# Conditioning weights stored partition by partition: longer rows for the same bytes

## The chip, the cores and the metric

The program runs on the 8 cores of one Trainium2 chip. Each core computes one of the 8 sequences of the batch with its own copy of the weights, and the cores exchange nothing. The time of a run is the device time of its slowest core, in microseconds.

## The reference, cut to what matters

Two layers are applied to an x of 2048 tokens by 1024 features. A conditioning vector c of 1024 elements makes six modulation vectors of 1024 per layer; everything else in the layer uses them.

```python
mod = jax.nn.silu(c) @ w_ada + b_ada            # (1024) @ (1024, 6144), once per layer
sh1, sc1, gt1, sh2, sc2, gt2 = jnp.split(mod, 6, axis=-1)
h = rms_norm(x, g_mix) * (1 + sc1) + sh1        # then one projection, two attentions, gates
x = x + gt1 * (mixed @ w_out)
h = rms_norm(x, g_mlp) * (1 + sc2) + sh2
x = x + gt2 * (square(relu(h @ w_up)) @ w_down)
```

The result of the projection is split into queries, keys and values of a sliding-window attention (names ending in a) and of a block-sparse one (ending in b), and into two gates.

## The kernel before, in words

Everything in the kernel is an item of one list that `make_plan` writes; each engine walks the list and executes its own part of an item, with semaphores between the engines. So the order of every queue is fixed by hand.

The conditioning product is made as columns: the 6144 outputs are 48 blocks of 128, and a block is 8 matmuls with a weight of 128x128 and one moving column (`silc`). The weights of a block lie in HBM as 128 partitions by 1024 float32, so one row of a block is 4 KB. GpSimd (POOL) issues the transfers and they convert to bf16 on the way, so that 4 KB read become 2 KB written. Sizes in the profile are those on the written side.

Layer 0 treats its first 16 blocks (shift and scale of the first norm) apart, because nothing can be projected before they are known. `first_ada_load` (L1382) brings them in four groups `d_fa0` to `d_fa3` of four blocks each: blocks 2i and 2i+1 (shift) and 8+2i and 9+2i (scale). Each group is two transfers of 512 KB, and the group's semaphore reaches 32 when both have landed. The weight `kb` (`load`, L1367, 1 MB written, rows of 16 KB in HBM) is issued between the third and the fourth group. The weight `qa` (also 1 MB) is the next item of POOL's queue that loads; it waits for the semaphore of the third group.

Meanwhile SyncE (SP) issues, in its own queue, the small inputs, the positions `pos` (L1442, 128 rows of 2 KB read with a leading dimension of 4), the vectors `vecs` and `sinks`, and the four 512 KB tiles of the first 512 tokens of x (L1449, rows of 4 KB). From `pos` the rotary table is computed on VectorE and ScalarE (item `rope`), written to HBM (L1452) and read back per sequence stage as `cs` (L1463, leading dimension of 4 again). After the first `cs` load SP waits for the fourth group of conditioning weights before it loads the next four tiles of x (L1459).

ScalarE squares the four x tiles as they land (L1054), POOL makes 1/rms, VectorE scales (L1199), TensorE transposes (L809). Then TensorE alternates: conditioning matmuls of groups 0 to 2 (`first_ada`, L820), the first three key projections for the parts of h that these make possible (`first_k`, L833), then group 3 and the rest of the same projections. From there a loop of 52 projection tiles runs (L873 the projection, L879 and L883 its norm and rotation), four sequence stages of 13.

The other 32 blocks of layer 0 come during that loop in 16 pairs (`ada_load`, L1390) into three slots, and their matmuls (`ada`, L847) stand at fixed places of the loop. A pair is one transfer of 512 KB. The 48 blocks of layer 1 come one at a time (256 KB each, two slots) during the MLP of layer 0. A refill is issued when TensorE has read the slot.

Of the kernel before, what the change touches and what calls it, by code (L numbers as in the profile page):

```python
# [15 lines left out]
L = 2  # L16
# [23 lines left out]
ADA_RING = (KV + 20480, TR + 3296)  # L40
# [82 lines left out]
def make_plan():  # L123
# [10 lines left out]
    def add(k, **kw):  # L134
        it = Item(k, **kw)
        P.append(it)
        return it
# [153 lines left out]
        add('first_k', c=i, t=early)  # L291
    first_scale(3)
    add('first_k', c=3, t=early)
    add('w_load', l=0, w='qa', free=('d_fa2', 32))

    for l in range(L):

# [27 lines left out]
        for t in range(NQ + 3):  # L325
            if 3 <= t:
                q = items[t - 3]
                n = base_qk + t - 3
# [331 lines left out]
def build_program():  # L660
# [10 lines left out]
    sink_d = din("sinks", [L, 8])  # L671
    cb_d = din("cb", [128, 640])
    cf_d = din("cf", [128, 4])
    ada_d = din("w_ada", [L, 48, 128, 1024])
    kva_d = din("w_kva", [L, 128, 2048])
    w4_d = din("w_kvq", [L, 4, 128, 4096])
    gw_d = din("w_gate", [L, 4, 128, 4096])
# [9 lines left out]
    with ExitStack() as st:  # L687
# [111 lines left out]
        def _(e):  # L799
            for it in plan:  # L800
# [10 lines left out]
                elif it.k == 'first_ada':  # L811

                    if it.c == 0:
                        e.wait_ge(sem['silu'], 1)
                    e.wait_ge(sem['d_fa%d' % it.c], 32)
                    need(e, it.t)
                    o, w = ps(it.t.b, 4), bf(ADA_FIRST[it.c], 4, 8, 128)
                    for c in range(4):
# [544 lines left out]
        @block.gpsimd  # L1363
        def _(e):
            def load(w, l):
                n = 2048 if w == 'kva' else 4096
                e.dma_start(out=bf(WOFF[w], n), in_=WSRC[w](l)).then_inc(sem['d_' + w], 16)  # L1367

            for it in plan:
                if it.k == 'init':  # L1370
                    e.dma_start(out=bf(TR, 640), in_=cb_d).then_inc(sem['d_cb'], 16)
                elif it.k == 'ones':
                    e.wait_ge(sem[it.free[0]], it.free[1])
                    e.memset(V[:, :, :, 64:65], 1.0).then_inc(sem['ones'], 1)
                elif it.k == 'first_ada_load':

                    for i in range(4):
                        if i == 3:
                            load('kb', 0)
                        a = ada_d[0, 0:16].rearrange('(v i c) p n -> i p v c n', v=2, i=4)[i]  # L1380
                        for v in range(2):
                            e.dma_start(out=bf(ADA_FIRST[i] + v * 4096, 2, 1024), in_=a[:, v]).then_inc(sem['d_fa%d' % i], 16)  # L1382
                elif it.k == 'w_load':
                    e.wait_ge(sem[it.free[0]], it.free[1])
                    load(it.w, it.l)
                elif it.k == 'ada_load':
                    if it.free is not None:
                        e.wait_ge(sem[it.free[0]], it.free[1])
                    slot, wd = it.m % ADA_SLOTS[it.l], ADA_W[it.l]
                    e.dma_start(out=bf(ADA_RING[it.l] + slot * wd * 2048, wd, 1024), in_=ada_d[it.l, it.c:it.c + wd].rearrange(  # L1390
                        'c p n -> p c n')).then_inc(sem['d_ada%d_%d' % (it.l, slot)], 16)
                elif it.k == 'mlp_load':
                    h, q = it.g % 2, it.p % 2
                    e.wait_ge(sem[it.free[0]], it.free[1])
                    if it.p < 2:
                        e.dma_start(out=bf(RW + h * 32768 + q * 8192, 4096), in_=up_d[it.l, it.g, q]).then_inc(
                            sem['d_up%d%d' % (h, q)], 16)
                    else:
                        e.dma_start(out=bf(RW + h * 32768 + 16384 + q * 8192, 4096), in_=dn_d[it.l, it.g, q]).then_inc(
                            sem['d_dn%d%d' % (h, q)], 16)  # L1400
                elif it.k == 'nrs':
                    c = slice(it.s * 4 + it.half * 2, it.s * 4 + it.half * 2 + 2)
                    e.wait_ge(sem['ss'], it.n * 2 + 2)
                    if it.n == 0:
                        e.wait_ge(sem['d_cf'], 16)
                    e.tensor_scalar(out=vtmp[:, c], in0=ss[:, c], scalar1=1.0 / D, scalar2=EPS, op0=ALU.mult,
                                    op1=ALU.add).then_inc(sem['vt'], 1)
                    e.wait_ge(sem['vt'], it.n + 1)
                    e.tensor_tensor(out=rstd[:, c], in0=vtmp[:, c], in1=negh, op=ALU.pow).then_inc(sem['rstd'], 1)
                elif it.k == 'nxp':  # L1410
                    e.wait_ge(sem['rstd'], it.n // 2 + 1)
                    if it.free is not None:
                        e.wait_ge(sem[it.free[0]], it.free[1])
                    c, o = it.s * 4 + it.tq, slice(it.half * 512, it.half * 512 + 512)
                    ins = e.tensor_scalar(out=xn[:, it.tq, o], in0=xt(it.s, it.tq)[:, o], scalar1=rstd[:, c:c + 1], scalar2=None,
                                          op0=ALU.mult)
                    if it.half:
                        ins.then_inc(sem['xnp'], 1)
                elif it.k == 'qk3':
                    sq_, xn_, r_, t_ = qkset(it.n)  # L1420
                    e.wait_ge(sem['xnq'], it.n + 1)
                    e.wait_ge(sem['d_csl%d' % (it.s % 2)], 16 * (2 * it.l + it.s // 2 + 1))
                    if it.n >= 4:
                        e.wait_ge(sem['qkd'], it.n - 3)
                    e.tensor_tensor(out=t_, in0=xn_, in1=cs(it.s)[:, 0], op=ALU.mult).then_inc(sem['tq'], 1)  # L1425
                elif it.k in ('cout', 'down'):
                    e.wait_ge(sem['ytmp'], it.n + 1)
                    if it.k == 'cout':
                        e.wait_ge(sem['d_xr%d_%d' % (it.s, it.tq)], 16 * (it.l + 1))
                    xh = xt(it.s, it.tq)[:, it.hf * 512:(it.hf + 1) * 512]  # L1430
                    if it.k == 'down':
                        e.wait_ge(sem['xadd'], it.n - 8)
                    e.tensor_tensor(out=xh, in0=xh, in1=yt(it.n), op=ALU.add).then_inc(sem['xadd'], 1)  # L1433
# [3 lines left out]
        def _(e):  # L1437
            for it in plan:
# [13 lines left out]
                    e.dma_start(out=cs_d, in_=csq.rearrange('p a b -> p (a b)')).then_inc(sem['d_cst'], 16)  # L1452
                    e.wait_ge(sem['d_cst'], 16)
                elif it.k in ('x1_load', 'x23_load'):
                    for s, name, v in (((1, 'd_fa3', 32),) if it.k == 'x1_load' else ((2, 'd_qb', 16), (3, 'd_kva', 16))):
                        e.wait_ge(sem[name], v)
                        for tq in range(4):
                            t = s * 4 + tq
                            e.dma_start(out=xt(s, tq), in_=x_d[t * 128:(t + 1) * 128]).then_inc(sem['d_x%d_%d' % (s, tq)], 16)  # L1459
# [68 lines left out]
    return np.ascontiguousarray(w.reshape(n, r // 128, 128, c).transpose(0, 2, 1, 3)).reshape(n, 128, (r // 128) * c)  # L1528


def _in_maps(x, c, positions, rms_mix, rms_mlp, b_ada, q_norm_swa, k_norm_swa, q_norm_moba, k_norm_moba,
             swa_sinks, w_ada, w_in, w_o_swa, w_o_moba, w_out, w_up, w_down):
    cb, cf = _host_consts()
# [2 lines left out]
    for l in range(L):  # L1536
# [10 lines left out]
    stack = lambda ws: np.stack([_tiled(w) for w in ws], axis=1)  # L1547
    shared = dict(
        vecs=vecs, sinks=np.ascontiguousarray(swa_sinks), cb=cb, cf=cf,
        w_ada=stack([w_ada[:, :, i * 128:(i + 1) * 128] for i in range(48)]),  # L1550
        w_kva=_tiled(w_in[:, :, 512:768]),
        w_kvq=stack([w_in[:, :, 1280:1792], w_in[:, :, 1792:2304], w_in[:, :, 0:512][:, :, perm], w_in[:, :, 768:1280]]),
        w_gate=stack([w_in[:, :, 2304 + i * 512:2304 + (i + 1) * 512] for i in range(4)]),
# [24 lines left out]
```

## Time and profile before

| what | value |
|---|---|
| median of 3 runs | 2154.31 us (2153.89 to 2156.17) |
| the profiled execution, its own time | 2150.06 us |
| its span on the slowest core, core 0 | 2148.3 us |
| spans of the other cores | 2133.7 to 2147.5 us |
| TensorE matmul busy | 1957.6 us, 91% of the span |
| VectorE, ScalarE, GpSimd busy | 1035.3, 845.5, 688.1 us |
| moved by DMA on core 0 | 136.94 MB, of it 85.11 MB by POOL's queue |

The span goes from the first to the last instruction of a core. Busy time counts an engine's instructions, and issuing a transfer is not counted. In the rows below, q0 is the queue of transfers that POOL issues and q1 that of SP's; their packets are rows of a transfer and, per transfer, 16 completions. L numbers are lines of the kernel. DMA names stand for destination and source, so SB<-w_ada is a load of conditioning weights.

### The profile page before, as it was taken

To read this page: it belongs to the slowest core of one execution; us is meant where nothing else is said; L and a number is where in the kernel's file an instruction comes from. 1 tells how busy PE (TensorE), PEld (TensorE's weight loads), DVE (VectorE), ACT (ScalarE), POOL (GpSimd) and SP (SyncE) were. 2 spreads that over 40 slices of the span, in tenths; PEclk is the share of its full clock that TensorE was granted. 3 is DMA by queue.
4 is the path that set the end of the run, shared out by engine and by line. 5 is a ranking of instruction groups with operands and counts; after the bars stand their busy time and mean duration, and the time that the engine had idled before them with its cause. 6 is when DMAs were issued, how large, how long until landed. Compare 5 with 4: busy or idle time off the path is not lost.

```text
span 2148.3 us, 42139 instructions; the slowest of 8 cores (2133.7 to 2148.3 us)
## 1 busy us (share of the span) xinstructions
PE 1957.6 (91%) x12902; PEld 946.2 (44%) x13132; DVE 1035.3 (48%) x1870; ACT 845.5 (39%) x1277; POOL 688.1 (32%) x657
## 2 busy tenths in 40 slices
PE   1787898999999999999999898899999999999997
PEld 1233454444444444444443345444544444444443
DVE  2466765433255334343557876543325543333433
ACT  2555445566644111111245654556664411111110
POOL 1566300101024444444445540010102433334334
PEclk9898999999999999999999999999999999999999
DMA  9674650110034534434662035011003331313112
GB/s 174 178 91 76 89 102 4 38 40 2 2 79 109 89 58 77 64 68 76 109 123 67 24 53 106 2 41 40 2 2 79 89 59 20 60 20 58 22 69 89
DMA packets 40434, 136.94 MB, mean 64 GB/s; under 512 B 8356, under 2 KB 8484, under 8 KB 33060
## 3 DMA queue, kind: packets, MB, share of 16 engines
q0 software_dynamic: 21936, 85.11, 24.2%
q1 hardware_dynamic: 18292, 49.13, 7.3%
q8 instruction: 124, 2.03, 0.4%
q14 instruction: 82, 0.67, 0.1%
HBM read 202.00 MB, written 17.32 MB: 102 GB/s over the span
## 4 chain that ended last, share of the span: by engine, by line
PE 79%; issue 6%; DVE 5%; DMA 5%; POOL 2%; ACT 2%; DVEq 0%; another core or an unknown queue 0%; POOLq 0%; ACTq 0%; SPq 0%
PE PS L1016 20%; PE PS L1008 20%; PE PS L981 10%; PE PS L989 5%; PE PS L998 5%; PE PS L947 4%; PE PS L873 3%; PE PS L925 3%; PE PS L921 2%; PE PS L893 2%; DMA SB<-w_kvq 2%; DMA SB<-cs 2%; PE PS L860 1%; DVE SB L1234 1%; DVE SB L1222 1%
## 5 line engine op out<-in xcount | busy, mean ns | idle before, releaser
L1433 POOL TENSOR_TENSOR SB<-SB 128x512 f32<-128x512 f32 x320 | 407.5, 1274 | 1088.1 <-DVE SB L1353 1087.9
L1016 PE MATMUL PS<-SB 128*128 128x512 bf16 x2004 | 478.2, 379 | 4.4 <-DVE SB L1359 1.8
L1008 PE MATMUL PS<-SB 128*128 128x512 bf16 x2001 | 476.4, 379 | 2.8
L1116 ACT ACTIVATE SB<-PS 128x512 f32<-128x512 f32 x256 | 152.7, 597 | 672.8 <-PE PS L1008 672.8
L1103 ACT ACTIVATE SB<-PS 128x1024 bf16<-128x1024 f32 (+3 forms) x382 | 329.4, 914 | 163.7 <-PE PS L925 106.6
L1359 DVE SCALAR_TENSOR_TENSOR SB<-PS,SB 128x512 bf16<-128x512 f32 x256 | 176.9, 691 | 408.9 <-ACT SB L1116 408.9
L1016 PEld LDWEIGHTS PS<-SB 128*128 128x128 bf16 x2048 | 199.8, 98 | 244.5 <-issue 4.7
L1353 DVE TENSOR_TENSOR SB<-PS,SB 128x512 f32<-128x512 f32 x320 | 220.7, 690 | 173.2 <-PE PS L1016 110.4
L1008 PEld LDWEIGHTS PS<-SB 128*128 128x128 bf16 x2048 | 196.3, 98 | 229.2 <-issue 0.2
L981 PE MATMUL PS<-SB 128*128 128x512 bf16 x1002 | 238.3, 379 | 11.3 <-DVE SB L1343 4.8
L873 PE MATMUL PS<-SB 128*128 128x512 bf16 x793 | 215.3, 394 | 19.1 <-DVE SB L1222 7.7
L1343 DVE SCALAR_TENSOR_TENSOR SB<-SB,PS 128x512 f32<-128x512 f32 x128 | 87.7, 685 | 262.7 <-PE PS L989 261.2
L981 PEld LDWEIGHTS PS<-SB 128*128 128x128 bf16 x1024 | 96.6, 98 | 132.6 <-issue 22.4
L1425 POOL TENSOR_TENSOR SB<-SB 128x512 f32<-128x512 bf16 x104 | 121.0, 1165 | 90.5 <-DVE SB L1222 85.1
L1109 ACT ACTIVATE SB<-PS 128x512 f32<-128x512 f32 x128 | 76.5, 597 | 177.1 <-PE PS L981 162.1
L989 PE MATMUL PS<-SB 128*128 128x512 bf16 x458 | 120.5, 380 | 8.3 <-issue 7.8
L947 PEld LDWEIGHTS PS<-SB 128*128 128x128 bf16 x2672 | 105.0, 97 | 49.0 <-issue 18.7
L873 PEld LDWEIGHTS PS<-SB 128*128 128x128 bf16 x808 | 78.6, 100 | 108.4 <-issue 35.8
L947 PE MATMUL PS<-SB 128*128 128x65 bf16 x2672 | 115.8, 193 | 10.2 <-DVE SB L1275 6.0
L998 PE MATMUL PS<-SB 128*128 128x512 bf16 x488 | 117.5, 391 | 6.2 <-DVE SB L1347 3.0
L1086 ACT ACTIVATE SB<-PS,SB 128x512 f32<-128x512 f32 x104 | 71.6, 689 | 113.6 <-PE PS L879 108.5
L925 PE MATMUL PS<-SB 64*128 64x512 bf16 (+3 forms) x640 | 103.9, 346 | 3.4 <-ACT SB L1103 2.5
(106 smaller groups left out, 1629.5 us busy)
## 6 DMA issues: line engine op xcount, KB each, us to landing
SB<-x SPq DMA_DIRECT2D x32, 512.0 KB, 6.9
SB<-w_up POOLq DMA_DIRECT2D x16, 1024.0 KB, 8.4
SB<-w_down POOLq DMA_DIRECT2D x16, 1024.0 KB, 8.4
SB<-w_ada POOLq DMA_DIRECT2D x24, 512.0 KB, 11.6
SB<-w_ada POOLq DMA_DIRECT2D x48, 256.0 KB, 4.3
SB<-w_kvq POOLq DMA_DIRECT2D x8, 1024.0 KB, 15.6
SB<-w_gate POOLq DMA_DIRECT2D x8, 1024.0 KB, 9.4
xsp<-SB SPq DMA_DIRECT2D x16, 512.0 KB, 3.4
```

Of the source, the lines that this page charges most:

```text
L873: ins = e.matmul(ps(it.t.b, 512), w[:, k, it.p * 128:it.p * 128 + 128], h[:, k], start=k == 0, stop=k == 7)
L925: ins = e.matmul(ps(b + hf, 512)[:, q0:512], kT[r, p, ks], A[r, 4 + p, q0:512], start=not s_['bias'], stop=True)
L947: ins = e.matmul(ps(4 + b, 260)[:, j * 65:(j + 1) * 65], p_[:, b, j * 128:(j + 1) * 128], V[:, c, hd], start=s_['first'] and j == 0, stop= ...
L981: ins = e.matmul(ps(it.t.b, 512), w[:, k, jc:jc + 128], h[:, k], start=k == 0, stop=k == 7)
L989: ins = e.matmul(ps(it.t.b, 512), w[:, k, it.j * 128:(it.j + 1) * 128], A[:, 4 * it.gi + k], start=k == 0, stop=k == 3)
L998: ins = e.matmul(ps(it.t.b, 512), m[:, k, it.tq * 128:(it.tq + 1) * 128], w[:, k], start=k == 0, stop=k == 7)
L1008: ins = e.matmul(ps(it.t.b, 512), w[:, k, fc:fc + 128], h[:, k], start=k == 0, stop=k == 7)
L1016: ins = e.matmul(ps(it.t.b, 512), u[:, f, it.tq * 128:(it.tq + 1) * 128], w[:, f], start=f == 0, stop=f == 7)
L1103: e.activation(out=Pb(s_['n'])[:, :, q0:512], in_=ps(s_['t'].b, 2, 512)[:, :, q0:512], func=AF.Exp, scale=SCALE).then_inc(sem['pexp'], 1)
L1353: e.tensor_tensor(out=yt(it.n), in0=ps(it.t.b, 512), in1=G[:, it.hf * 512:(it.hf + 1) * 512], op=ALU.mult).then_inc(sem['ytmp'], 1)
L1359: e.scalar_tensor_tensor(out=ub(it.ub)[:, it.f], in0=ps(it.t.b, 512), scalar=0.0, in1=sqb(it.n), op0=ALU.is_gt, op1=ALU.mult).then_inc(sem ...
L1433: e.tensor_tensor(out=xh, in0=xh, in1=yt(it.n), op=ALU.add).then_inc(sem['xadd'], 1)
```

## The change

The host stores the conditioning weights of a layer as 128 partitions by 48 x 1024 elements, so all blocks of one partition lie side by side (192 KB). In layer 0 the first 16 blocks are put in the order of the four groups. A group is then one transfer whose rows are 16 KB in HBM (four blocks); a pair is one transfer with rows of 8 KB; the single blocks of layer 1 still have rows of 4 KB, now 192 KB apart from partition to partition. The four groups' semaphores reach 16 in place of 32, and the places that wait for them follow. Bytes, slots, matmuls and the order of all items stay.

```diff
-    add('w_load', l=0, w='qa', free=('d_fa2', 32))
+    add('w_load', l=0, w='qa', free=('d_fa2', 16))
...
-    ada_d = din("w_ada", [L, 48, 128, 1024])
+    ada_d = din("w_ada", [L, 128, 48 * 1024])
...
-                    e.wait_ge(sem['d_fa%d' % it.c], 32)
+                    e.wait_ge(sem['d_fa%d' % it.c], 16)
...
-                        a = ada_d[0, 0:16].rearrange('(v i c) p n -> i p v c n', v=2, i=4)[i]
-                        for v in range(2):
-                            e.dma_start(out=bf(ADA_FIRST[i] + v * 4096, 2, 1024), in_=a[:, v]).then_inc(sem['d_fa%d' % i], 16)
+                        e.dma_start(out=bf(ADA_FIRST[i], 4096), in_=ada_d[0, :, 4096 * i:4096 * i + 4096]).then_inc(
+                            sem['d_fa%d' % i], 16)
...
-                    e.dma_start(out=bf(ADA_RING[it.l] + slot * wd * 2048, wd, 1024), in_=ada_d[it.l, it.c:it.c + wd].rearrange(
-                        'c p n -> p c n')).then_inc(sem['d_ada%d_%d' % (it.l, slot)], 16)
+                    e.dma_start(out=bf(ADA_RING[it.l] + slot * wd * 2048, wd * 1024), in_=ada_d[it.l, :, it.c * 1024:(it.c + wd) * 1024]).then_inc(sem['d_ada%d_%d' % (it.l, slot)], 16)
...
-                    for s, name, v in (((1, 'd_fa3', 32),) if it.k == 'x1_load' else ((2, 'd_qb', 16), (3, 'd_kva', 16))):
+                    for s, name, v in (((1, 'd_fa3', 16),) if it.k == 'x1_load' else ((2, 'd_qb', 16), (3, 'd_kva', 16))):
...
+def _conditioning(w):
+
+    cols = [list(range(48)) for l in range(L)]
+    cols[0][:16] = [c for i in range(4) for c in (2 * i, 2 * i + 1, 8 + 2 * i, 9 + 2 * i)]
+    rows = w.reshape(L, 8, 128, 48, 128).transpose(0, 2, 3, 1, 4)
+    return np.stack([np.ascontiguousarray(rows[l][:, cols[l]]).reshape(128, 48 * 1024) for l in range(L)])
```

## Rows read from the trace of the kernel before

**Rows 1.** Spans of the cores, with the mean granted TensorE clock.

```profile
core 0: 2148.3 us, clock 0.986
core 2: 2133.7 us, clock 0.987
core 7: 2147.5 us, clock 0.984
```

**Rows 2.** Stretches of core 0: busy of each engine, granted clock, DMA share, GB/s.

```profile
0.00:50.00 50.00, 4.81 (x80) 4.78 (x81) 9.84 (x20) 10.11 (x15) 9.50 (x19) 1.00 0.93 170
...
100.00:150.00 50.00, 39.49 (x268) 18.30 (x270) 34.04 (x57) 31.57 (x59) 40.89 (x39) 0.97 0.67 79
...
500.00:2140.00 1640.00, 1574.05 (x9778) 752.28 (x9954) 773.36 (x1355) 598.15 (x914) 541.07 (x509) 1.00 0.28 57
```

**Rows 3.** Timeline of core 0: start, duration, instruction, idle time before it and releaser.

```profile
17.74 0.43 DVE L1133 CAST SB<-SB 128x512 f32<-128x512 int32 x1 [16.29 <-DMA SB<-pos]
...
26.38 0.33 SPq L1452 DMA_DIRECT2D cs<-SB  x1
...
40.70 1.06 ACT L1054 ACTIVATE SB<-SB 128x1024 bf16<-128x1024 f32 x1 [2.00 <-DMA SB<-x]
...
43.38 0.58 SPq L1463 DMA_DIRECT2D SB<-cs  x1
...
44.71 3.57 PE L809 MATMUL PS<-SB 128*128 128x128 bf16 x32 [44.71 <-DVE SB L1199]
47.30 0.62 POOL L1367 DMA_DIRECT2D SB<-w_kvq  x1 [4.26 <-DMA SB<-w_ada]
...
53.42 5.47 PE L833 MATMUL PS<-SB 128*128 128x512 bf16 x17 [1.43 <-DMA SB<-w_kvq]
...
62.17 0.94 PE L820 MATMUL PS<-SB 128*128 128x1 bf16 x32 [3.28 <-DMA SB<-w_ada]
...
65.04 2.34 PE L833 MATMUL PS<-SB 128*128 128x512 bf16 x5 [1.93 <-ACT SB L1045]
...
70.57 2.35 POOL L1425 TENSOR_TENSOR SB<-SB 128x512 f32<-128x512 bf16 x2
```

**Rows 4.** Timeline of TensorE on core 7.

```profile
42.14 3.57 PE L809 MATMUL PS<-SB 128*128 128x128 bf16 x32 [42.14 <-DVE SB L1199]
...
62.34 0.99 PE L820 MATMUL PS<-SB 128*128 128x1 bf16 x32 [4.29 <-DMA SB<-w_ada]
```

**Rows 5.** DMA queues from 22 to 26 us: packets, MB, share of 16 engines.

```profile
q0 software_dynamic: 196, 0.38, 56.0%
q1 hardware_dynamic: 191, 0.67, 47.1%
```

**Rows 6.** DMA queues, 656 to 660, then 660 to 664 us; POOL's rows 16 KB.

```profile
q0 software_dynamic: 97, 0.67, 80.2%
q1 hardware_dynamic: 100, 0.35, 23.1%
...
q0 software_dynamic: 81, 0.66, 82.7%
q1 hardware_dynamic: 82, 0.33, 22.3%
```

**Rows 7.** The four x loads issued between 648 and 650 us.

```profile
L1480 SPq DMA_DIRECT2D SB<-x x4: 327/340/369, 648.2 to 650.0; - x4
...
DMA to landing us min/median/max: 4.9/8.7/17.2
```

**Rows 8.** DMA queues from 66 to 70 us, four x tiles almost alone.

```profile
q1 hardware_dynamic: 416, 1.51, 94.5%
q0 software_dynamic: 2, 0.01, 1.3%
```

**Rows 9.** Busy tenths of the 16 DMA engines, 172 to 200 us.

```profile
DMA  2222222100054999969994000000000000008799
```

**Rows 10.** Issues of L1390, min/median/max ns: pairs at 100 to 200 us, singles at 900 to 1000.

```profile
L1390 POOL DMA_DIRECT2D SB<-w_ada x13: 716/775/807, 101.7 to 195.9; - x13
...
L1390 POOL DMA_DIRECT2D SB<-w_ada x13: 571/571/571, 900.6 to 999.7; - x13
...
DMA to landing us min/median/max: 3.7/3.9/6.9
```

**Rows 11.** The chain that ended last on core 0, pieces from 120 to 219 us.

```profile
120.09 0.71 issue
...
127.32 0.36 POOL SB L1390
...
133.45 38.53 DMA SB<-cs
...
178.70 0.81 POOL SB L1390
...
182.20 0.78 POOL SB L1390
...
218.17 12.45 DMA SB<-w_ada
```

More of the change, by code:

```diff
@@ L1549, in _in_maps @@
         vecs=vecs, sinks=np.ascontiguousarray(swa_sinks), cb=cb, cf=cf,
-        w_ada=stack([w_ada[:, :, i * 128:(i + 1) * 128] for i in range(48)]),
+        w_ada=_conditioning(w_ada),
         w_kva=_tiled(w_in[:, :, 512:768]),
```

## The prediction

> **What bounds the kernel now.** I read the spans of the cores first. Core 0 ends at 2148.3 us, core 2 at 2133.7 [rows 1], although all compute the same. The stretches say where time is left: from 500 to 2140 us TensorE is busy 1574.05 of 1640 us, so nothing that a transfer does can give much there. In the first 50 us it is busy 4.81 us while the DMA engines are at 0.93 [rows 2]. So the change can act in two places: the start, which waits for transfers, and the projection loop from 100 to 230 us, where GpSimd is busy 40.89 of 50 us [rows 2] and issues the pairs.
>
> The timeline of the start shows two streams that race on the same DMA engines [rows 3]. SP's stream: pos landed at 17.7, the last x tile of the first stage at 40.7, and from it hangs the first transpose at 44.71. POOL's stream: the third group landed at 47.3 (qa is issued on it), kb at about 53, the fourth group at about 62. TensorE started at 44.71 because of x, then idled 1.43 us for kb and 3.28 us for the fourth group, and went on with L833 at 65.04. On core 7 the same idle is 4.29 us [rows 4]. So x set the beginning, and the fourth group held up the end by 3.3 to 4.7 us on core 0 (the second if the 1.43 us count too). That sum is all that an earlier landing of the conditioning weights can win at the start. If x becomes later by more than that, the start becomes longer.
>
> **How the two queues share.** From 22 to 26 us, 196 rows of POOL's queue went beside 191 of SP's [rows 5]: one to one, by rows and not by bytes (0.38 MB written, 0.76 read, against 0.67). From 656 to 664 us POOL's rows were the long ones (16 KB read) and SP's again 4 KB rows of x: 97 to 100 and 81 to 82 [rows 6]. Still one to one. The price of one row of each is 4 us x 16 / 196 = 0.33 us with short rows, and 8 us x 16 / 178 = 0.72 us with long ones. There the four x tiles landed after 4.9, 8.7 (median) and 17.2 us [rows 7]: long rows from POOL delay SP's stream.
>
> The Trainium skill ("DMA: Bandwidth & Descriptors", section "Queues, rings and completion order", with the packet size in "SWDGE vs HWDGE vs iDMA") has each engine go round the queues by packet, and a packet preferably not above 4096 bytes. By that rule a 16 KB row would take four turns and SP's stream would lose nothing. The long rows of 656 to 664 us speak against the splitting; what it would do is rival C.
>
> **The change part by part.**
>
> First loads. Eight transfers become four with rows four times as long. An engine's share of POOL's stream up to the fourth group falls from 128 short + 8 long (kb) rows to 32 + 8 = 40 long rows. qa, issued on the third group, now comes after 24 rows x 0.72 = 17 us plus the start, so near 22 to 25 us in place of 47.3, and puts 8 more long rows before SP's: 48.
>
> SP's stream on an engine: pos, then vecs (256 rows of 272 bytes, 16 per engine), sinks (8), x (32). pos has 128 rows. The cs load has the same leading dimension of 4 and kept the DMA engines at 2 tenths, so 3 or 4 of 16 [rows 9]. I take 32 rows of pos on each of four engines, 88 rows in all there, and 56 on the others.
>
> After, on those four: 48 long rows each beside one of SP's (32 of pos, 16 of vecs), 48 x 0.72 = 34.6 us. What is left, 8 sinks rows and 32 of x, runs alone: 416 rows of x in 4 us over 16 engines are 0.154 us each [rows 8], so 5 us. With a start at 3.6 us and some 1.5 us (an estimate: the difference between the last rows of a tile and its landing) the last x tile lands at 45. The same sum for before, 88 x 0.33 + 5.1, gives 34, and 40.7 was measured: short by 6.6, a factor of 1.2 on the part after the start. With that factor after is 53. Bounds from below: if qa did not get ahead, 40 x 0.72 + 5 + 5.1 = 39, no later than now. So the last x lands between 39 and 53; I take 48, between the two sums that include qa, since the alternation and qa's earlier issue follow from rows and only the factor is open. That is 7.3 us later than now.
>
> The rotary table hides behind it: pos lands at 3.6 + 32 x 0.72 = 27 to 31 in place of 17.7, its chain to the cs write took 8.6 us [rows 3], so 35 to 40, and ScalarE is free again before the last x. The cs write queues behind x (now 2.7 us from the last x to the cs load), the load then starts near 51 in place of 43.4 and has until 70.57 plus the delay, where POOL first needs it [rows 3]. It is the next thing to be late: were x at 53 and the load as slow as now (to about 62, 18.6 us), it would land at 74 and just touch that.
>
> Sum of the start: x later by 7.3, less the waits that vanish because kb and the fourth group now land before it (at 3.6 + 40 x 0.72 = 32 to 40). These are 3.3 to 4.7 on core 0, 4.3 on core 7; I take 4: **+3.3 us**. From below (x at 39) -3.3 to -4.7, since then all the waits go and nothing comes; from above (x at 53) +8 to +9.
>
> POOL's issues. The pairs cost 775 ns to issue, transfers with 128 rows 571 [rows 10]: 0.2 us less for each of 16 pairs, 3.2 in all, if POOL were always the bound. In the chain four pairs stand with their issue (127.32, 178.70, 182.20 and, as a piece without a name, 120.09) [rows 11]: **-0.8 us**. The first loads are issued 3 us sooner (four issues of about 0.6 in place of eight of 0.74), covered by the transfers themselves.
>
> Pairs in flight. Same bytes, half the rows. SP's rows beside them (the gates, cs at 133.45, 38.53 us in the chain [rows 11]) outnumber POOL's in the ring, so they end when the bytes end: 0. The last pair took 12.45 us and TensorE waited for it; I give nothing, bound -3.5 (the wait).
>
> Layer 1. Singles keep 4 KB rows, 192 KB apart. They land in 3.9 us (median) and are issued every 8.3 us (13 from 900.6 to 999.7) into two slots [rows 10], so twice 3.9 would still be covered. 0.
>
> Semaphore values: 0. Net +3.3 - 0.8 = **+2.5 us**. Against the profiled execution's own 2150.06 this is 2152.6. The median of the runs stands 4.25 above that execution, so 2154.31 + 2.5 = **2157 us**.
>
> **The rivals.** 0.2% is 4.3 us, about what a measurement of this kernel can tell from no change.
>
> A, the forecast: x last, at 45 to 50, net 0 to +4.3. Chance 0.46. 2154 to 2158.6.
>
> B, slower by more: SP's stream starves. It decides when the last x lands after about 50. Then the transposes start after 54 and the waits that vanish pay for less than half. For it: the factor 1.2, and cs behind x. Against it: long rows moved at 0.72 us for 20 KB, more per engine than short ones (8 KB in 0.33), so the bytes may be through earlier. At x = 53: +8.3 - 0.8 = 7.5, so 2162; with cs touching as well 2166. Chance 0.38.
>
> C, faster: SP's rows are not held up, because long rows are taken in parts or because fewer rows leave more bandwidth. x stays at 40.7 or before, the waits go: -3.3 to -4.7, pairs -0.8, at best the last pair -3.5. Price -4 to -9: 2145 to 2150. For it: only that the bytes are the same and rows fewer. Against it: [rows 6, 7]. Chance 0.12, most of it beyond 0.2%.
>
> D, the layout in HBM: rows that lay side by side are now 192 KB apart, and the singles land later than their slots allow, beyond about 12 us. Each would stop TensorE; two of these with 5 us each give +10, 2164. For it stands no row. Chance 0.04. The Trainium skill, same page, section "Latency and other measured facts", tells of lost rate at large power-of-two row pitches (207 GB/s at 512 KiB, 103 at 4 MiB, full 214); 192 KiB is none of these, and no run here shows it.
>
> **How the numbers follow.** Slower by over 0.2%: 0.37 of B and D's, and 0.03 of A's edge: 0.40. Faster: 0.11 of C. Within: 0.49. The likeliest case gives 2157 with a range of its own of 2154 to 2159. The range for 8 in 10 takes A, most of B and the near end of C: 2149 to 2165.
>
> **What would show it.** Right: L820 waits for no conditioning group any more; qa issued near 22 to 25 us; the last L1054 of the first stage starts near 48 and the first L809 near 52; L833's second part near 68; pairs issued in about 0.57 us. Queue counts one to one in the first 20 us with POOL's rows at 8 KB written. Wrong: x at or before 41 (C), or L809 after 56, or L1425 or L1231 waiting for cs near 70 (B). Waits of L847 in layer 1 would be D. If L809 comes at 52 and the end still moves elsewhere, the loop from 100 to 230 us has taken back or lost the rest, through cs or the last pair, and my zeros there fail.

## The result, and the profile after

The changed kernel takes 2164.09 us (median) against 2153.89 for the kernel before in the same session: ratio 1.0043 with a 95% interval of 1.003 to 1.0056. By the ratio, which leaves out the one slow run of nine that each kernel had, it is slower by about 9.3 us; the medians lie 10.2 apart. The forecast was 2157, with 2149 to 2165 as its range, so the result lies at the range's upper end. The direction and the place hold, three of its sizes do not, and one term is missing from it.

Spans of the changed kernel, which answer [rows 1]:

```profile
core 0: 2148.2 us, clock 0.989
core 1: 2156.6 us, clock 0.988
...
core 7: 2152.5 us, clock 0.987
```

Over the eight cores the mean span goes from 2141.4 to 2149.2 us, by +7.8. A single core is a poor witness: core 0 alone shows no change (2148.3 before). Where below a number is called a mean, it is the mean over the eight cores of the start of the same instruction in each core's timeline.

Stretches of core 0 (busy of PE, PEld, DVE, ACT, POOL, then granted clock, DMA share, GB/s), which answer [rows 2]:

```profile
0.00:50.00 50.00, 0.00 (x0) 0.00 (x0) 6.51 (x13) 3.62 (x4) 3.54 (x10) 1.00 0.84 158
...
500.00:2140.00 1640.00, 1572.82 (x9746) 751.66 (x9922) 773.32 (x1353) 596.01 (x912) 539.67 (x508) 1.00 0.29 57
```

From 500 us on TensorE is as busy as before (1572.82 against 1574.05 us). In the first 50 us it does nothing at all, where it had worked 4.81 us. Here is why, in the timeline of core 0 (start, duration, instruction, idle time before it and releaser), to be read beside [rows 3]:

```profile
40.36 0.43 DVE L1133 CAST SB<-SB 128x512 f32<-128x512 int32 x1 [38.90 <-DMA SB<-pos]
...
47.85 1.06 ACT L1036 ACTIVATE SB<-SB 128x1024 f32<-128x1024 f32 x1 [44.92 <-DVE SB L1156]
...
50.22 0.21 ACT L1039 ACTIVATE SB<-SB 128x16 f32<-128x16 f32 x1
...
51.75 1.06 ACT L1054 ACTIVATE SB<-SB 128x1024 bf16<-128x1024 f32 x1
...
55.47 1.06 ACT L1054 ACTIVATE SB<-SB 128x1024 bf16<-128x1024 f32 x1
...
57.79 1.03 POOL L1367 DMA_DIRECT2D SB<-w_kvq  x1
...
59.51 3.57 PE L809 MATMUL PS<-SB 128*128 128x128 bf16 x32 [59.51 <-DVE SB L1199]
66.76 5.52 PE L833 MATMUL PS<-SB 128*128 128x512 bf16 x17
72.12 0.94 PE L820 MATMUL PS<-SB 128*128 128x1 bf16 x32
74.83 1.24 PE L833 MATMUL PS<-SB 128*128 128x512 bf16 x5 [1.77 <-ACT SB L1045]
```

pos lands at 40.36 instead of 17.74. The rotary table's chain hangs on it: its last step on ScalarE (L1036) starts at 47.85. The four squares of x (L1054) then run one after another from 51.75 to 55.47, 1.24 us apart, and none of them names x as its releaser: x was there first. The transposes start at 59.51 instead of 44.71. After that TensorE waits for no conditioning group and not for kb, as forecast; L820 stands there without a wait, and so it does on core 7 [rows 4].

On core 1, the slowest, the same queue of transfers stops ScalarE at another place:

```profile
43.08 1.06 ACT L1036 ACTIVATE SB<-SB 128x1024 f32<-128x1024 f32 x1 [40.12 <-DVE SB L1156]
...
48.69 0.22 ACT L1039 ACTIVATE SB<-SB 128x16 f32<-128x16 f32 x1 [3.26 <-DMA SB<-sinks]
```

There the sinks are last. Six of eight cores wait for them, by 1.34 to 7.99 us; cores 0 and 4, where pos came last of all, do not. Loads behind pos in SP's queue land, on core 0, so (issue to landing; x issued from 4.2 to 7.7 us):

```profile
L1447 SPq DMA_DIRECT2D SB<-x x4: 572/763/1859, 4.2 to 7.7; - x4
...
DMA to landing us min/median/max: 44.7/45.1/45.6
```

So x lies between 49 and 53 us, at the upper end of the 39 to 53 of the forecast.

The queues of core 0 at 12 to 14, 20 to 24 and 28 to 32 us (packets, MB, share of 16 engines), to be set beside [rows 5, 6]:

```profile
q0 software_dynamic: 52, 0.32, 98.7%
q1 hardware_dynamic: 50, 0.03, 7.5%
...
q0 software_dynamic: 81, 0.66, 100.1%
q1 hardware_dynamic: 80, 0.04, 6.2%
...
q0 software_dynamic: 64, 0.51, 78.7%
q1 hardware_dynamic: 65, 0.16, 18.5%
```

One to one in each stretch, completions counted with the rows, although POOL's queue moves sixteen times the bytes of SP's in the middle one. From 5 to 9 us, with pos at the head of SP's queue, it is 80 to 19, about what one to one on four of the sixteen engines would give (20). The Trainium skill ("DMA: Bandwidth & Descriptors", section "Queues, rings and completion order") lets each engine go round its queues by packets and not by bytes; the counts agree as far as bytes have no weight, and the packet itself no run here shows.

The pairs (issue ns min/median/max), to be set beside [rows 10], on core 1:

```profile
L1389 POOL DMA_DIRECT2D SB<-w_ada x16: 535/604/637, 108.1 to 220.2; - x16
```

From 775 to 604 ns, 0.17 us less for each of 16 pairs.

### The profile page after: what moved, and what is told of

It reads as the page before. It is cut to its first block, busy times and chain, and to the rows that moved or that the text cites. A ratio compares the mean times of both kernels' runs of the same rounds, so it can differ in the third digit from the quotient of the medians.

```text
span 2156.6 us, 42365 instructions; the slowest of 8 cores (2142.6 to 2156.6 us)
## 1 busy us (share of the span) xinstructions
PE 1980.5 (92%) x13132; PEld 945.2 (44%) x13132; DVE 1035.9 (48%) x1870; ACT 844.8 (39%) x1277; POOL 681.5 (32%) x653
## 4 chain that ended last, share of the span: by engine, by line
PE 80%; DVE 6%; issue 5%; DMA 3%; ACT 2%; POOL 2%; DVEq 0%; another core or an unknown queue 0%; POOLq 0%; SPq 0%; ACTq 0%
PE PS L1016 20%; PE PS L1008 20%; PE PS L981 10%; PE PS L989 5%; PE PS L998 5%; PE PS L947 4%; PE PS L873 4%; PE PS L925 3%; PE PS L893 2%; PE PS L921 2%; DMA SB<-sinks 2%; DVE SB L1222 1%; DVE SB L1234 1%; DVE PS L1231 1%; PE PS L860 1%
## 5 line engine op out<-in xcount | busy, mean ns | idle before, releaser
L1008 PE MATMUL PS<-SB 128*128 128x512 bf16 x2048 | 485.2, 381 | 0.4 <-issue 0.3
L1016 PE MATMUL PS<-SB 128*128 128x512 bf16 x2048 | 482.9, 380 | 2.0 <-DVE SB L1359 1.8
L981 PE MATMUL PS<-SB 128*128 128x512 bf16 x1024 | 245.4, 383 | 8.7 <-DVE SB L1343 6.1
L873 PE MATMUL PS<-SB 128*128 128x512 bf16 x808 | 211.7, 386 | 12.4 <-ACT SB L1073 8.0
L1423 POOL TENSOR_TENSOR SB<-SB 128x512 f32<-128x512 bf16 x104 | 120.7, 1163 | 83.6 <-DVE SB L1222 81.7
L1109 ACT ACTIVATE SB<-PS 128x512 f32<-128x512 f32 x128 | 76.4, 597 | 180.3 <-PE PS L981 165.4
L989 PE MATMUL PS<-SB 128*128 128x512 bf16 x512 | 132.3, 381 | 0.2
L873 PEld LDWEIGHTS PS<-SB 128*128 128x128 bf16 x808 | 76.5, 98 | 106.5 <-issue 31.9
L998 PE MATMUL PS<-SB 128*128 128x512 bf16 x512 | 119.9, 388 | 3.1 <-DVE SB L1347 3.0
```

What stands on the lines that cost most here:

```text
L873: ins = e.matmul(ps(it.t.b, 512), w[:, k, it.p * 128:it.p * 128 + 128], h[:, k], start=k == 0, stop=k == 7)
L981: ins = e.matmul(ps(it.t.b, 512), w[:, k, jc:jc + 128], h[:, k], start=k == 0, stop=k == 7)
L989: ins = e.matmul(ps(it.t.b, 512), w[:, k, it.j * 128:(it.j + 1) * 128], A[:, 4 * it.gi + k], start=k == 0, stop=k == 3)
L998: ins = e.matmul(ps(it.t.b, 512), m[:, k, it.tq * 128:(it.tq + 1) * 128], w[:, k], start=k == 0, stop=k == 7)
L1008: ins = e.matmul(ps(it.t.b, 512), w[:, k, fc:fc + 128], h[:, k], start=k == 0, stop=k == 7)
L1016: ins = e.matmul(ps(it.t.b, 512), u[:, f, it.tq * 128:(it.tq + 1) * 128], w[:, f], start=f == 0, stop=f == 7)
```

## The experiments

One table carries most of them. Times are means over eight cores, in us: the start of pos's first conversion, of the fourth square of x, of the first transposes (L809), of the second part of L833, and of the first attention matmul (L911). In kernels with one more input the line numbers are higher by one. The diffs show the lines that matter; semaphore counts and host code that follow from them are left out.

| kernel | pos | 4th square | L809 | L833, 2nd | L911 | ratio to before [95%] |
|---|---|---|---|---|---|---|
| before | 17.8 | 38.0 | 42.0 | 63.1 | 247.6 | 1 |
| changed | 36.0 | 54.3 | 58.4 | 73.5 | 253.8 | 1.0043 [1.003, 1.0056] |
| only first loads long | 37.4 | 54.0 | 58.0 | 73.4 | 255.9 | 1.0048 [1.0035, 1.0061] |
| only pairs and singles changed | 17.7 | 37.7 | 41.7 | 62.9 | 245.1 | 0.9983 [0.9973, 0.9993] |
| changed, pos over 16 engines | 14.8 | 47.2 | 51.2 | 66.7 | 248.0 | 0.9999 [0.999, 1.0008] |
| changed, first rows of 8 KB | 29.2 | 54.6 | 58.6 | 74.1 | 255.8 | 1.0032 [1.0021, 1.0043] |
| before, pos over 16 engines | 11.6 | 31.8 | 35.8 | 58.4 | 243.2 | 0.9987 [0.9976, 0.9997] |
| changed, pos spread, x first | 14.9 | 46.1 | 50.1 | 65.4 | 246.0 | 0.9998 [0.9987, 1.001] |
| old first loads, new pairs, pos spread, x first | 11.6 | 25.2 | 29.3 | 58.6 | 242.0 | 0.997 [0.9961, 0.9979] |
| the same, cs spread | 11.7 | 25.3 | 29.3 | 54.2 | 236.2 | 0.9957 [0.9942, 0.9973] |

**Only the first loads long.** The four groups lie in a tensor of their own, one behind the other; pairs and singles are those of before.

```diff
-    ada_d = din("w_ada", [L, 128, 48 * 1024])
+    ada_d = din("w_ada", [L, 48, 128, 1024])
+    adaf_d = din("w_ada_first", [4, 128, 4096])
...
-                        e.dma_start(out=bf(ADA_FIRST[i], 4096), in_=ada_d[0, :, 4096 * i:4096 * i + 4096]).then_inc(
+                        e.dma_start(out=bf(ADA_FIRST[i], 4096), in_=adaf_d[i]).then_inc(
```

> Only the first loads change: four transfers with rows of 16 KB as in the changed kernel, but each group lies by itself in HBM with rows 16 KB apart; pairs and singles are those of before. Theory T (POOL's long rows go one to one with SP's rows and hold up pos, sinks and x): the start is that of the changed kernel, first transpose L809 at 57 to 60 us on all cores against 38 to 45 before, ratio to before 1.003 to 1.006. Theory U (the loss comes from rows 192 KB apart, or from the pairs and singles): L809 at 38 to 46, ratio 0.999 to 1.001.

The loss is all there: 1.0048, with the transposes at 58.0 against 58.4 us. Here the rows of a group lie one behind the other in HBM, 16 KB apart, so neither the 192 KB between them nor anything after the start made the loss. Rival D is out.

**Only the pairs and singles changed.** The counterpart: the first sixteen blocks as before, the rest as in the changed kernel.

```diff
-                        a = ada_d[0, 0:16].rearrange('(v i c) p n -> i p v c n', v=2, i=4)[i]
+                        a = adaf_d.rearrange('(v i c) p n -> i p v c n', v=2, i=4)[i]
...
-                    e.dma_start(out=bf(ADA_RING[it.l] + slot * wd * 2048, wd, 1024), in_=ada_d[it.l, it.c:it.c + wd].rearrange(
-                        'c p n -> p c n')).then_inc(sem['d_ada%d_%d' % (it.l, slot)], 16)
+                    e.dma_start(out=bf(ADA_RING[it.l] + slot * wd * 2048, wd * 1024), in_=ada_d[it.l, :, it.c * 1024:(it.c + wd) * 1024]).then_inc(sem['d_ada%d_%d' % (it.l, slot)], 16)
```

> The complement: the first loads are the eight transfers of before with rows of 4 KB, and the pairs (rows of 8 KB) and singles (rows 192 KB apart) are the new ones. Theory T: the start is that of before, L809 at 38 to 45, ratio 0.998 to 1.001, the gain at most the 0.2 us per pair that POOL saves. Theory U: ratio 1.003 or more, with waits of L847 for w_ada above the 0.6 to 7.2 us per core of before.

This half of the change is a gain, 0.9983, at the lower edge of what was expected. The start is that of before (41.7 and 62.9 us), the loop is 2.3 us shorter: L833's second part to L911 takes 182.2 us instead of 184.5. Between the changed kernel and the one before this in the table it is 180.3 against 182.5, 2.2 us. Twice the same term.

**pos over all engines, in the changed kernel.** The load of pos takes four rows of 512 positions and repeats each on 32 partitions, by an access pattern whose first dimension is 4. Four transfers of 32 partitions move the same bytes.

```diff
-                    e.dma_start(out=posi, in_=bass.AP(pos_d.tensor, 0, [[512, 4], [0, 32], [1, 512]])).then_inc(sem['d_pos'], 16)
+                    for q in range(4):
+                        e.dma_start(out=posi[32 * q:32 * q + 32], in_=bass.AP(pos_d.tensor, 512 * q, [[0, 32], [1, 512]])).then_inc(sem['d_pos'], 16)
...
-                    e.wait_ge(sem['d_pos'], 16)
+                    e.wait_ge(sem['d_pos'], 64)
```

> The changed kernel with pos loaded in four transfers of 32 partitions each in place of one with a leading dimension of 4. Theory V (a part of T: the 32 pos rows sit on four engines, each behind a long row, and the rotary table, sinks and the squares wait for them): pos lands at 10 to 14 us in place of 30 to 41, the squares of x start when x lands, L809 at 44 to 48, ratio 0.998 to 1.002. T without V (the other engines are as late): pos is early, x still lands at 49 to 53, L809 at 54 or later, ratio 1.002 or more.

The ratio is as expected, 0.9999. But pos spread helps the kernel before as well (below, 0.9987), and only like with like tells what is left of the loss. By the ratios it is 0.0012, which the two intervals do not separate from nothing; by the traces the first attention is still 4.8 us later (248.0 against 243.2) where it was 6.2, and the transposes 15.4 (51.2 against 35.8) where they were 16.4. So the pattern of pos adds to the loss but does not make it. How the start came out is only half as expected, as ScalarE on core 0 shows:

```profile
36.84 0.21 ACT L1039 ACTIVATE SB<-SB 128x16 f32<-128x16 f32 x1 [11.28 <-DMA SB<-sinks]
...
44.36 1.06 ACT L1054 ACTIVATE SB<-SB 128x1024 bf16<-128x1024 f32 x1 [6.01 <-DMA SB<-x]
...
48.23 1.06 ACT L1054 ACTIVATE SB<-SB 128x1024 bf16<-128x1024 f32 x1
```

pos is early now and ScalarE waits for the sinks, then for x itself. L809 comes at 51.2, not at 44 to 48. It is the same stream, one place further down.

**First rows of 8 KB.** Each group in two transfers, with half the row.

```diff
-                        e.dma_start(out=bf(ADA_FIRST[i], 4096), in_=ada_d[0, :, 4096 * i:4096 * i + 4096]).then_inc(
-                            sem['d_fa%d' % i], 16)
+                        for v in range(2):
+                            e.dma_start(out=bf(ADA_FIRST[i] + 4096 * v, 2048), in_=ada_d[0, :, 4096 * i + 2048 * v:4096 * i + 2048 * v + 2048]).then_inc(
+                                sem['d_fa%d' % i], 16)
```

> The changed kernel with each first group in two transfers of two blocks, so rows of 8 KB in the same layout (192 KB apart). Theory T: with half the length of POOL's rows the start lies between, pos at 22 to 28 us, L809 at 48 to 52, ratio 1.000 to 1.003. Theory U: as slow as the changed kernel, ratio 1.003 to 1.006, since the layout is the same.

A miss of theory T. pos does come late between the two (29.2), but the transposes start as late as in the changed kernel (58.6), and the ratio is 1.0032. These are the numbers of theory U, but its reason, the layout, does not hold for the long rows: with only the first loads long they lie 16 KB apart and lose as much. Rows of 8 KB that lie close together were not run. On core 0:

```profile
30.75 0.43 DVE L1133 CAST SB<-SB 128x512 f32<-128x512 int32 x1 [29.30 <-DMA SB<-pos]
...
47.16 1.06 ACT L1054 ACTIVATE SB<-SB 128x1024 bf16<-128x1024 f32 x1 [4.35 <-DMA SB<-x]
...
51.01 1.06 ACT L1054 ACTIVATE SB<-SB 128x1024 bf16<-128x1024 f32 x1 [2.70 <-DMA SB<-x]
```

Now x is what is late. Half the row does not halve the price of a turn (one row of each queue), and there are more turns. pos's 32 rows on an engine give a price, counted from the 3.6 us at which the prediction lets its sums begin: (17.8 - 3.6) / 32 = 0.44 us beside short rows, (29.2 - 3.6) / 32 = 0.80 beside 8 KB, (36.0 - 3.6) / 32 = 1.01 beside 16 KB. A fixed part is in these prices: with only 8 rows of pos on an engine, in the two kernels with pos spread, the same division gives 1.00 and 1.40. The x tiles in the next two runs check the first price and the third without it (0.44 and 0.98); 0.80 has no such check.

Before x's end stand 88 rows of SP's on the four engines that carry pos. With 16 KB, 40 of them are paid at 1.01 and 48 run alone at 0.154, the forecast's price [rows 8]; with 8 KB 64 rows and kb's 8 are paid at 0.80, and 16 run alone; with short rows all 88 are paid, at 0.44. That makes 48, 60 and 39 us, an estimate from these prices. For 8 KB it is some 10 us too high (the last square starts at 54.6), so it tells why the middle length is no middle course, and not how late x comes. Why, on core 0, the DMA share is under 0.1 after 48 us, while x is not all there, this run does not settle.

**pos over all engines, in the kernel before.** The same edit of pos and of its wait.

```diff
-                    e.dma_start(out=posi, in_=bass.AP(pos_d.tensor, 0, [[512, 4], [0, 32], [1, 512]])).then_inc(sem['d_pos'], 16)
+                    for q in range(4):
+                        e.dma_start(out=posi[32 * q:32 * q + 32], in_=bass.AP(pos_d.tensor, 512 * q, [[0, 32], [1, 512]])).then_inc(sem['d_pos'], 16)
```

> The kernel before with pos alone changed: four transfers of 32 partitions. If the 32 pos rows on four engines are what made those engines late also with short rows of POOL's, the last x tile lands 3 to 6 us sooner (before: 33.8 to 40.7 as the fourth square's start), the fourth group of conditioning weights by 55 to 58 in place of 57.8 to 62.3, ratio to before 0.997 to 0.999. If they were late for another reason, nothing moves, ratio 0.999 to 1.001.

As expected: L809 6.2 us earlier (35.8), L833's second part 4.7 us earlier, 0.9987. The access pattern of pos held the kernel before up as well; there a turn is cheap and it costs 6 us. The second and the fourth square of x wait for their tiles, on core 1:

```profile
24.05 1.06 ACT L1054 ACTIVATE SB<-SB 128x1024 bf16<-128x1024 f32 x1 [0.57 <-DMA SB<-x]
...
31.08 1.06 ACT L1054 ACTIVATE SB<-SB 128x1024 bf16<-128x1024 f32 x1 [2.53 <-DMA SB<-x]
```

Between them lie 16 rows of x on an engine, so a turn beside short rows costs 7.03 / 16 = 0.44 us. The Trainium skill ("DMA: Bandwidth & Descriptors", section "Why a DMA increments its semaphore by 16 and not by 1") has a transfer take as many engines, up to 16, as divide its slowest dimensions; with a first dimension of 4 that makes four engines. The landing, 17.8 against 11.6 us, agrees.

**x ahead of the small loads, in the changed kernel (f6 in what follows).** With pos spread as well, the four x tiles are issued before vecs and sinks, and the sinks' exponential moves to the first attention tile, which spares ScalarE a table load at the start.

```diff
+                    for tq in range(4):
+                        e.dma_start(out=xt(0, tq), in_=x_d[tq * 128:(tq + 1) * 128]).then_inc(sem['d_x0_%d' % tq], 16)
                     v0 = vec(0, 0, 68)
...
-                    e.activation(out=esink, in_=esink, func=AF.Exp).then_inc(sem['esk'], 1)
...
+                    if it.l == 0 and it.steps[0]['n'] == 0:
+                        e.wait_ge(sem['d_sink'], 16)
+                        e.activation(out=esink, in_=esink, func=AF.Exp).then_inc(sem['esk'], 1)
```

> The changed kernel with pos in four transfers and SP's x tiles issued before vecs and sinks; the exponential of the sinks is moved from the start to the first attention tile, so that ScalarE does not wait for sinks ahead of the squares. Theory T (a turn per row): vecs and sinks are 24 rows per engine and cost 24 turns behind long rows, near 20 us, though they are 2% of the bytes; without them ahead x lands by 32 to 38 us against 44 to 48 with pos spread alone, L809 at 36 to 42, ratio 0.994 to 0.998. Rival W (x waits for bytes, not for turns): x at 43 or later, L809 at 48 or later, ratio 0.999 to 1.001.

The start that the theory promised, 32 to 38 us, did not come: L809 at 50.1, the ratio 0.9998. The rival's numbers came: x is there when POOL's long rows are through. ScalarE on core 1:

```profile
24.51 1.06 ACT L1051 ACTIVATE SB<-SB 128x1024 bf16<-128x1024 f32 x1
...
30.46 1.06 ACT L1051 ACTIVATE SB<-SB 128x1024 bf16<-128x1024 f32 x1 [4.80 <-DMA SB<-x]
...
38.72 1.06 ACT L1051 ACTIVATE SB<-SB 128x1024 bf16<-128x1024 f32 x1 [7.11 <-DMA SB<-x]
...
46.12 1.06 ACT L1051 ACTIVATE SB<-SB 128x1024 bf16<-128x1024 f32 x1 [6.26 <-DMA SB<-x]
```

Each of the last three squares waits for its x tile, and they come 7.8 us apart ((46.12 - 30.46) / 2). A tile has 8 rows on an engine, so a turn costs 0.98 us. The queues of core 0 from 28 to 32 us show the turns:

```profile
q0 software_dynamic: 73, 0.47, 70.5%
q1 hardware_dynamic: 73, 0.23, 17.9%
```

x, with 8 rows of pos ahead of it, has 40 rows on an engine, and so have the four groups and kb: all of them are paired, wherever x stands. Theory T had priced the 24 rows of vecs and sinks as turns that go away; but with pos spread 24 of SP's 64 rows ran alone in any order. Whether x waits for turns or, as the rival has it, for bytes, this run does not tell; the next one does.

**The best of both (f7).** The kernel with only pairs and singles changed, with the edits of pos, of the order of x and of the sinks' exponential from above. Against the changed kernel:

```diff
-                        e.dma_start(out=bf(ADA_FIRST[i], 4096), in_=ada_d[0, :, 4096 * i:4096 * i + 4096]).then_inc(
-                            sem['d_fa%d' % i], 16)
+                        a = adaf_d.rearrange('(v i c) p n -> i p v c n', v=2, i=4)[i]
+                        for v in range(2):
+                            e.dma_start(out=bf(ADA_FIRST[i] + v * 4096, 2, 1024), in_=a[:, v]).then_inc(sem['d_fa%d' % i], 16)
```

> The first loads with rows of 4 KB as before, pairs and singles in the new layout, and SP's queue as in f6. Theory T: 40 rows of SP's per engine beside short rows of POOL's at 0.33 us are through by 18 to 22 us, L809 at 24 to 28; then the fourth group and kb set the end of the start, at 48 to 54 for the second part of the first projections against 60 to 65 before; ratio 0.993 to 0.996 and below f6. Rival: the order of the queues only moves the wait, since the bytes to the fourth group are the same; then as f6.

The fourth square starts at 25.2 and L809 at 29.3, 21 us sooner than in f6, beside the same bytes in shorter rows: x waits for turns and not for bytes. But TensorE then waits for POOL's stream. On core 0:

```profile
29.55 3.57 PE L810 MATMUL PS<-SB 128*128 128x128 bf16 x32 [29.55 <-DVE SB L1200]
...
45.06 5.67 PE L834 MATMUL PS<-SB 128*128 128x512 bf16 x18 [6.78 <-DMA SB<-w_kvq]
56.44 0.99 PE L821 MATMUL PS<-SB 128*128 128x1 bf16 x32 [5.71 <-DMA SB<-w_ada_first]
```

So L833's second part comes at 58.6, later than the 48 to 54 expected, and the ratio is 0.997, not 0.993 to 0.996. Of the 12.7 us won at the first transposes against the kernel before, 8.2 go into these waits.

**The same with cs spread.** Each load of the rotary table as four transfers of 32 partitions, like pos.

```diff
-                    e.dma_start(out=cs(it.s).rearrange('p a b -> p (a b)'), in_=bass.AP(
-                        cs_d.tensor, it.s * 32768, [[0, 4], [1024, 32], [1, 1024]])).then_inc(sem['d_csl%d' % (it.s % 2)], 16)
+                    for q in range(4):
+                        e.dma_start(out=cs(it.s)[32 * q:32 * q + 32].rearrange('p a b -> p (a b)'), in_=bass.AP(
+                            cs_d.tensor, it.s * 32768, [[1024, 32], [1, 1024]])).then_inc(sem['d_csl%d' % (it.s % 2)], 16)
```

> f7 with the cs loads in four transfers of 32 partitions each as well. If the cs loads hold up the projection loop because they run on four engines (before: L1231 waits for cs up to 5.8 us on a core), those waits go and the ratio is 0.001 to 0.003 below that of f7. If the loop gives such waits back elsewhere, as f7 within 0.001.

0.9957 [0.9942, 0.9973]: faster than the kernel before and the changed one. It is 0.0013 below f7, the size expected, but the two intervals overlap; the traces say more, with the first attention 5.8 us earlier than in f7. The way is not the expected one. In f7 the waits for cs had already gone, but for 1.9 us on core 7. What goes now is TensorE's wait for the fourth group, over the eight cores from 5.4 to 1.0 us on average. On core 0:

```profile
51.82 0.94 PE L821 MATMUL PS<-SB 128*128 128x1 bf16 x32 [0.78 <-DMA SB<-w_ada_first]
54.31 2.72 PE L834 MATMUL PS<-SB 128*128 128x512 bf16 x6 [1.55 <-ACT SB L1043]
```

5.71 us of wait have become 0.78. Only the cs load differs between the two runs; that it had stood beside rows of the fourth group on four engines is the reading that fits, and no row here names the engine.

## Why the prediction was right and where it was wrong

Its sum was +7.3 - 4 - 0.8 = +2.5 us. Its terms as measured, from the table:

- first transposes: +16.4 (42.0 to 58.4) where 7.3 was forecast
- waits of TensorE that vanish: -6.0 (L809 to L833's second part is 21.1 before, 15.1 after) where 4 was forecast
- TensorE's clock after these waits: -2.1, not forecast
- pairs: -2.2 where 0.8 was forecast

That is +6.1 at the first attention, and +6.2 was measured (247.6 to 253.8). The clock's term is checked by the kernel with only the first loads long: from L833's second part to L911 it takes 182.5 us against 184.5 before. Of the remaining 1.6 us up to the +7.8 of the mean span, nothing here says where they are; spans of single executions scatter by more than that.

**Right: the mechanism.** Rows alternate one to one whatever their length, SP's stream pays for it, and it is rival B that came, x after 50, and not the likeliest case. C is refuted by the counts and by the kernel with only the first loads long. The rival's price, +7.5 at x = 53, is close to the +7.8 of the mean span and to the +9.3 of the runs, but partly by luck: it is 12.3 for x less 4 and 0.8, and 16.4, 6.0, 2.1 and 2.2 were measured. Its terms were all too small, and the errors cancel in part.

**Wrong: "pos lands at 3.6 + 32 x 0.72 = 27 to 31", and so "ScalarE is free again before the last x".** It landed at 30.5 to 41.2 on the eight cores. The price of 0.72 us a pair was read where only four x tiles stood against POOL's rows [rows 6], and its 178 packets include completions: 1.33 MB in rows of 8192 bytes are 162 rows, so 0.79 us. (In the same way the 416 packets of [rows 8] are 369 rows by their 1.51 MB, 0.173 us each.) From 16 to 40 us core 0 of the changed kernel moved 3.39 MB in POOL's queue, 414 long rows, so 24 x 16 / 414 = 0.93 us as a mean over the engines, and the four with pos paid about 1.01. The start of the kernel before already held a warning [rows 3]: pos at 17.74 makes 0.44 us a row, not the 0.33 of the queue counts. The forecast's factor of 1.2 does not cover it: with it pos lands at 3.6 + 32 x 0.72 x 1.2 = 31.2, the upper end given. With 1.01 its own sum for x would have been 3.6 + 40 x 1.01 + 48 x 0.154 + 1.5 = 52.9, which is where x landed. With pos at 36 the rotary chain, the sinks and two table loads stand on ScalarE until 50, and four squares of 1.24 us follow. So the last square starts at 55.47 on core 0, 2 us or more behind x (7.7 + 45.6 = 53.3 at the latest): that part was not in the forecast at all.

**Wrong: "qa issued near 22 to 25 us".** It was issued at 57.79 on core 0. POOL's program has the 1/rms of the first four x tiles ahead of it, in two halves, whose first step (L1404) waits for the squares of SP's stream. On core 0 after:

```profile
4.32 0.58 POOL L1380 DMA_DIRECT2D SB<-w_ada  x1
54.38 0.19 POOL L1404 TENSOR_SCALAR SB<-SB 128x2 f32<-128x2 f32 x1 [49.47 <-ACT SB L1054]
...
57.79 1.03 POOL L1367 DMA_DIRECT2D SB<-w_kvq  x1
```

The same steps stood there before (L1406), and behind them qa's wait for the third group looked like the whole wait:

```profile
34.62 0.18 POOL L1406 TENSOR_SCALAR SB<-SB 128x2 f32<-128x2 f32 x1 [26.17 <-ACT SB L1054]
...
42.00 0.19 POOL L1406 TENSOR_SCALAR SB<-SB 128x2 f32<-128x2 f32 x1 [6.34 <-ACT SB L1054]
```

So 40 long rows stood ahead of SP's, not 48. This error and the price of a turn pull x opposite ways; without the first, the forecast would have been more wrong.

**Undersized: the waits that vanish.** kb's wait counts as well as the fourth group's, and the 4 us lie near the fourth group's alone (3.28 on core 0, 4.29 on core 7).

**Missed: the clock.** In the kernel before the second part of L833 follows a wait for the fourth group, and the granted clock is 0.50 there, then 0.62 (core 0, 65 to 70 and 70 to 75 us; columns as above). From 60 to 65 us TensorE worked 0.94 us, and the clock was 0.85.

```profile
65.00:70.00 5.00, 3.44 (x8) 0.94 (x7) 0.75 (x1) 1.77 (x3) 0.00 (x0) 0.50 0.97 383
70.00:75.00 5.00, 5.00 (x16) 1.75 (x16) 3.85 (x6) 2.46 (x4) 3.12 (x4) 0.62 0.82 158
```

In the changed kernel TensorE comes to the same place without that wait, and the clock is 1.00 (core 0, 75 to 80 us). It falls there too, to 0.72 from 65 to 70 us, but is back before the second part:

```profile
75.00:80.00 5.00, 3.28 (x13) 0.99 (x12) 1.44 (x3) 2.94 (x5) 1.26 (x2) 1.00 0.26 93
```

0.50 is the lower of its two levels, 1.2 of 2.4 GHz. Four matmuls of L873 on core 0, before:

```profile
70.17 1.88 PE L873 MATMUL PS<-SB 128*128 128x512 bf16 x4
```

And after:

```profile
78.87 1.02 PE L873 MATMUL PS<-SB 128*128 128x512 bf16 x4
```

From L833's second part to the second L883 behind it the mean is 8.48 us before, and 8.42 and 8.75 in the two other kernels with short first loads and the old order; it is 6.35 in the changed kernel and 6.36 to 6.49 in the four others with long first loads, where no such wait is left. So a transfer that comes in time gave back its wait and some 2 us more. The last two kernels of the table take 7.60 and 7.77. In the last the fourth group's wait is only 0.78 us on core 0, but kb's, 6.49 us, stands ahead of it; how much each wait costs in clock is therefore not shown.

**Undersized: the pairs.** Only four issues of the pairs stood in the chain, and 0.8 was taken for them. What the chain does not show is that GpSimd's step of the rotation (L1425 before, L1423 after) stands behind each issue, and VectorE waits for it. These waits from 80 to 250 us on core 0 (us in total, times, longest), before:

```profile
DVE SB L1234 <- POOL SB L1425: 28.9, 17, 4.5
```

And after:

```profile
DVE SB L1234 <- POOL SB L1423: 26.8, 18, 4.0
```

Means are 28.5 and 25.9, less by 2.6; 16 issues shorter by 0.17 make 2.7; the loop became shorter by 2.2. The upper bound of the forecast, 3.2, was nearer than its value. That the shorter issues are the whole cause, and no part of it lies in the landing of the pairs, was not tried by itself.

**Right, as far as the runs show: zero for the pairs in flight, for layer 1 and for the layout.** TensorE is as busy from 500 us on as before, rows 16 KB apart lose as much as rows 192 KB apart, and L847 waits for conditioning weights by 0 to 7.8 us in all after and 0.6 to 7.2 before, without a pattern over the cores.

## What to carry to other kernels

A longer row makes its own transfer cheaper to issue, and every row of another queue on the same engine dearer, because the two queues alternate row by row, as the counts show. So before rows are lengthened, count the rows of whatever runs beside them up to the first wait, on the engine that carries most of them, and price a turn from a landing in that very stretch. Here the answer is to take the long rows where nothing runs beside them that is waited for (the pairs), to leave them where x races them, and to spread pos and cs over all engines: 0.9957.

## What the runs showed of the hardware that was not expected

- A turn of two queues grows less than the row: 0.44, 0.80 and 1.01 us beside rows of 4, 8 and 16 KB, from pos's landing with its rows of 2 KB on the other side; 0.44 and 0.98 beside 4 and 16 KB, from the spacing of x tiles. Rows of 8 KB delay x as much as rows of 16 KB (58.6 and 58.4 us to the transposes); that their turns are more in number is the estimate's reason.
- The same long row costs 0.79 us a turn in one stretch of the kernel (162 rows in 8 us, [rows 6]) and 0.93 to 1.01 at its start.
- After a wait of 3.28 us for a transfer at the start [rows 3] TensorE's granted clock was 0.50 from 65 to 70 us and 0.62 from 70 to 75; over the eight cores the stretch from L833's second part to the second L883 behind it took 2.1 us longer than in the changed kernel, where that wait is gone.
